# Three heads' gates written by plain scatters, with duplicates summed by VectorE, in a two-layer decoder kernel

### What is the reference?

```python
def chunk(xc):
    q = (xc @ w_q).reshape(ch, PEER_HEADS, 2, half)            # 8 heads
    s = jnp.einsum('thpd,hpnd->thpn', q, sub_keys)             # 128 sub-keys on each side
    v1, i1 = lax.top_k(s[:, :, 0], PEER_TOPK)                  # 16
    v2, i2 = lax.top_k(s[:, :, 1], PEER_TOPK)
    cand = (v1[..., :, None] + v2[..., None, :]).reshape(ch, PEER_HEADS, PEER_TOPK * PEER_TOPK)
    vals, ci = lax.top_k(cand, PEER_TOPK)
    e = (take_along_axis(i1, ci // PEER_TOPK) * N_KEYS + take_along_axis(i2, ci % PEER_TOPK))
    g = jax.nn.softmax(vals, axis=-1)
    u = u_tab[e]                                               # 16384 experts of width 1024
    act = jax.nn.gelu(jnp.einsum('td,thkd->thk', xc, u)) * g
    return jnp.einsum('thk,thkd->td', act, v_tab[e])
```

### What was edited?

Heads 0, 1 and 2 are written with plain DMAs instead of head 0 alone, each head after the one before has landed. So that a later plain write loses nothing, VectorE keeps the experts and gates of the earlier heads, compares each new expert with the up to 32 earlier ones of its token, and adds the equal ones' gates to the value that is written; the factor `plain` is 1 in heads 0 to 2 and 0 after them, while the comparison runs in every head. Head 0 now has eight u tiles like the others, and the loop runs over heads 0 to 6.

```diff
-R0 = 4
-G0 = R0 + (PH - 1) * RT
+G0 = PH * RT
+PLAIN = 3
+NE = (PLAIN - 1) * TOPK
...
     def scatter(self, pool, gmat, to, gates, h):
-        if h == 0:
-            for j in range(HW):
+        if h > 0:
+            pool.wait_ge(self.scattered.sem, self.scattered.base + 16 * HW * h)
+        if h < PLAIN:
+            for j in range(h * HW, (h + 1) * HW):
                 pool.indirect_dma_start(place, bass.IndirectOffsetOnAxis(ap=to[:, j:j + 1], axis=0), gates[:, j:j + 1], None
                                         ).then_inc(self.scattered.sem, 16)
             return
-        pool.wait_ge(self.scattered.sem, self.scattered.base + 16 * HW * h)
...
+        before = gm[:].rearrange("p b a t -> p (b a t)")[:, 0:2 * TD * HK].rearrange("p (c t n) -> p c t n", c=2, t=TD)
+        same = flat[:, 2 * D:2 * D + HW * NE].rearrange("p (t k n) -> p t k n", t=TD, k=TOPK)
...
             queries(0)
-            head(0, True, first=True)
-            with pe.Fori(1, PH - 1) as h:
+            with pe.Fori(0, PH - 1) as h:
                 head(h, True)
             head(PH - 1, False)
...
+                dve.memset(before, 0.0)
+                dve.memset(plain[:, 0:PLAIN], 1.0)
+                dve.memset(plain[:, PLAIN:PH], 0.0)
...
             def give(h):
...
+                dve.tensor_tensor(same, bc(at[:, 0:TD, :].unsqueeze(3), [P, TD, TOPK, NE]),
+                                  bc(before[:, 0, :, 0:NE].unsqueeze(2), [P, TD, TOPK, NE]), ALU.is_equal)
+                dve.drain()
+                dve.tensor_tensor(same, same, bc(before[:, 1, :, 0:NE].unsqueeze(2), [P, TD, TOPK, NE]), ALU.mult)
+                dve.drain()
+                dve.tensor_reduce(again[:].rearrange("p t k -> p (t k)"), same.rearrange("p t k n -> p (t k) n"), AX.X, ALU.add)
+                dve.tensor_copy(before[:, 0, :, here], at[:, 0:TD, :])
...
-                dve.tensor_tensor(gates[:, bass.ds(h * HW, HW)].rearrange("p (t k) -> p t k", t=TD), share[:, 0:TD, :],
-                                  bc(total[:, 0:TD].unsqueeze(2), [P, TD, TOPK]), ALU.mult).then_inc(given.sem, 1)
-                dve.drain()
+                dve.tensor_tensor(before[:, 1, :, here], share[:, 0:TD, :], bc(total[:, 0:TD].unsqueeze(2), [P, TD, TOPK]), ALU.mult)
+                dve.drain()
+                dve.scalar_tensor_tensor(out=gates[:, bass.ds(h * HW, HW)].rearrange("p (t k) -> p t k", t=TD), in0=again[:],
+                                         scalar=plain[:, bass.ds(h, 1)], in1=before[:, 1, :, here], op0=ALU.mult,
+                                         op1=ALU.add).then_inc(given.sem, 1)
+                dve.drain()
...
-                low(4, 2)
+                up.low(dve, h * RT + (GT + 4), 0)
...
                 keys_of(1)
                 give(h)
-                low(7, 3)
+                up.low(dve, h * RT + (GT + 7), 1)
```

More of the change, by code:

```diff
@@ L141, in bc @@
     return ap.to_broadcast(shape)
-def tile(h, first=False):
-    return 0 if first else h * RT + (R0 - RT)
 Nsa = namedtuple("Nsa", "proj keys vals gates kc vcp masks")
@@ L1810, in peer @@
         row = k.sb(c, f"ro_row{l}", [P, TOPK])
+        again = k.sb(c, f"ro_again{l}", [P, TD, TOPK])
+        plain = k.sb(c, f"ro_plain{l}", [P, PH])
         wqh, wql = (x[:, 0, :, :].rearrange("p a (c m) -> p a c m", c=DC) for x in (vh, vl))
@@ L1846, in head @@
                         load_queries(h + 1, b)
-                for j in range(R0 if first else RT):
-                    up.load(sp, tile(h, first) + (GT + j), j % GT)
+                for j in range(RT):
+                    up.load(sp, h * RT + (GT + j), j % GT)
                     if not (first and j == 0):
-                        up.keep(sp, zmat, tile(h, first) + (j - 1), (j - 1) % GT)
+                        up.keep(sp, zmat, h * RT + (j - 1), (j - 1) % GT)
                     if more and j == 1:
@@ L1930, in scores, with head @@
                     last.then_inc(scored.sem, 1)
-            def head(h, more, first=False):
-                n = R0 if first else RT
+            def head(h, more):
                 scores(h)
-                for j in range(n):
-                    up.product(pe, tile(h, first) + j, j % GT)
-                    if more and j == n // 2 - 1:
+                for j in range(RT):
+                    up.product(pe, h * RT + j, j % GT)
+                    if more and j == RT // 2 - 1:
                         queries(h + 1)
             queries(0)
-            head(0, True, first=True)
-            with pe.Fori(1, PH - 1) as h:
+            with pe.Fori(0, PH - 1) as h:
                 head(h, True)
@@ L2018, in head @@
                     act.activation(sc[:, b, :, :], pss[:, b, :, :], ACT.Copy).then_inc(s_stored.sem, 1)
-                for j in range(n):
-                    up.gelu(act, tile(h, first) + j, j % GT)
-                    up.high(act, tile(h, first) + (GT + j), j % GT)
+                for j in range(RT):
+                    up.gelu(act, h * RT + j, j % GT)
+                    up.high(act, h * RT + (GT + j), j % GT)
                     if more and j < 2:
                         high_queries(h + 1, j)
-                    if more and j == n // 2 - 1:
+                    if more and j == RT // 2 - 1:
                         keep_queries(h + 1)
-                    if j == n - 2:
+                    if j == RT - 2:
                         exps(h)
@@ L2033, in _ @@
             keep_queries(0)
-            head(0, True, first=True)
-            with act.Fori(1, PH - 1) as h:
+            with act.Fori(0, PH - 1) as h:
                 head(h, True)
@@ L2195, in head @@
                 drop_first_eight(pairs[:2])
-                low(0, 0)
+                up.low(dve, h * RT + GT, 0)
                 if more:
@@ L2199, in head @@
                 drop_first_eight(pairs[2:])
-                low(1, 1)
+                up.low(dve, h * RT + (GT + 1), 1)
                 if more:
@@ L2203, in head @@
                 next_eight()
-                low(2)
+                up.low(dve, h * RT + (GT + 2), 0)
                 candidates()
-                low(3)
+                up.low(dve, h * RT + (GT + 3), 1)
                 drop_best_eight()
-                low(4, 2)
+                up.low(dve, h * RT + (GT + 4), 0)
                 next_best_eight()
                 shift(h)
-                low(5)
+                up.low(dve, h * RT + (GT + 5), 1)
                 picks()
                 keys_of(0)
-                low(6)
+                up.low(dve, h * RT + (GT + 6), 0)
                 keys_of(1)
                 give(h)
-                low(7, 3)
+                up.low(dve, h * RT + (GT + 7), 1)
             tokens()
@@ L2223, in _ @@
                 up.low(dve, a, a)
-            head(0, True, first=True)
-            with dve.Fori(1, PH - 1) as h:
+            with dve.Fori(0, PH - 1) as h:
                 head(h, True)
```

### What does the profiler show before the change?

How to read it: one execution, slowest core, us unless ns; L and a number is a source line. 1 busy time by engine, 2 the same in 40 slices (tenths; PEclk the granted TensorE clock), 3 DMA queues, 4 the chain that set the end, 5 groups by cost and what they waited for, 6 DMA issues and landing times. The chain is left out here.

```text
span 3461.3 us, 47416 instructions
## 1 busy us (share of the span) xinstructions
PE 3244.8 (94%) x14962; PEld 2627.5 (76%) x14962; DVE 2058.7 (59%) x4064; ACT 1236.4 (36%) x1853; POOL 1831.6 (53%) x1315
## 2 busy tenths in 40 slices
PE   8777999999996999999698988999999997999998
PEld 6566888888885888888566666888888886888887
DVE  4546676752221888888445646676742222888887
ACT  3433332333442333333324633232332222333333
POOL 0000778887877655554000001778877877555553
PEclk9888999999998999999899998999999998999999
DMA  9412465566666999998841002465666666999997
GB/s 330 171 49 84 118 149 119 134 149 145 143 144 167 329 348 346 353 347 315 300 140 50 1 25 90 120 146 119 136 145 143 145 145 188 353 352 350 353 348 278
DMA packets 386117, 680.91 MB, mean 197 GB/s; under 512 B 134256, under 2 KB 226416, under 8 KB 385776
## 3 DMA queue, kind: packets, MB, share of 16 engines
q1 hardware_dynamic: 191728, 494.73, 42.2%
q0 software_dynamic: 144896, 134.82, 18.4%
q10 hardware_dynamic: 49408, 50.33, 4.4%
HBM read 559.79 MB, written 119.93 MB: 196 GB/s over the span
## 5 line engine op out<-in xcount | busy, mean ns | idle before, releaser
L1710 POOL DMA_INDIRECT gate_matrix<-pe_misc x672 | 1119.9, 1667 | 273.3 <-issue 233.7
L403 PE MATMUL up_ps<-up_hhi,up_hi 128*128 128x512 f32 x2048 | 801.1, 391 | 11.2 <-DVE up_lo L394 11.2
L403 PE MATMUL up_ps<-up_hlo,up_hi 128*128 128x512 f32 x2048 | 799.2, 390 | 0.0
L403 PE MATMUL up_ps<-up_hhi,up_lo 128*128 128x512 f32 x2048 | 799.0, 390 | 0.0
L394 DVE TENSOR_TENSOR up_lo<-up_raw,up_hi 128x1024 fp32r<-128x1024 f32 x256 | 314.0, 1227 | 742.4 <-ACT up_hi L390 733.1
L1958 PE MATMUL ex_psy<-ex_vh,ex_ah 128*128 128x512 f32 x1536 | 603.4, 393 | 52.0 <-DVE ex_al L2261 51.9
L1958 PE MATMUL ex_psy<-ex_vl,ex_ah 128*128 128x512 f32 x1536 | 601.3, 391 | 0.0
L1958 PE MATMUL ex_psy<-ex_vh,ex_al 128*128 128x512 f32 x1536 | 600.9, 391 | 0.0
L1705 POOL DMA_INDIRECT gate_matrix<-pe_misc x96 | 101.9, 1062 | 854.7 <-DVE pe_misc L2179 826.0
L403 PEld LDWEIGHTS up_ps<-up_hhi,up_hi 128*128 128x128 f32 x2048 | 385.9, 188 | 91.6 <-DVE up_lo L394 12.0
L1720 POOL DMA_INDIRECT ex_gv<-in_v,ga_at x256 | 265.2, 1036 | 351.1 <-DVE x_sb L2240 338.1
(11 more groups left out here) (345 smaller groups left out, 3748.3 us busy)
## 6 DMA issues: line engine op xcount, KB each, us to landing
up_raw<-in_uT SPq DMA_DIRECT2D x256, 512.0 KB
ro_wq<-in_v SPq DMA_DIRECT2D x256, 512.0 KB, 5.6
gelu<-up_z SPq DMA_DIRECT2D x256, 256.0 KB, 2.1
gate_matrix<-ga_at ACTq DMA_DIRECT2D x16, 3072.0 KB, 18.7
pe_misc<-gelu SPq DMA_DIRECT2D x256, 192.0 KB, 5.5
ex_gm<-gate_matrix SPq DMA_DIRECT2D x128, 384.0 KB, 5.6
ro_wq<-in_peer_wq SPq DMA_DIRECT2D x32, 512.0 KB, 4.6
gate_matrix<-pe_misc POOLq DMA_INDIRECT x768
```

What stands on the lines that cost most here:

```text
L403: last = pe.matmul(self.ps[:, a, :], w[:, a, dc, :], h[:, dc, :], start=(dc == 0 and m == 0), stop=(dc == DC - 1 and m == 2))
L1710: pool.indirect_dma_start(place, bass.IndirectOffsetOnAxis(ap=to[:, j:j + 1], axis=0), gates[:, j:j + 1], None, compute_op=ALU.add).then_i ...
```

### How long did it take before?

| | |
|---|---|
| time, median of 3 | 3452.88 us (3451.13 to 3460.58) |
| profiled execution | 3463.49 us, span 3461.3 us |
| busy: PE, DVE, POOL, ACT | 94%, 59%, 53%, 36% |
| mean granted clock of TensorE | 0.967 |
| adding scatter, L1710 (x672) | mean 1667 ns each |
| plain scatter, L1705 (x96) | mean 1062 ns each |
| chain that ended last | POOL 17%, DMA 11%, issue 5%, DVE 3% |

### What was predicted before the run?

TensorE was taken to set the pace through the u products, then wait for the scatters. Gains of 52 and 18 us less 68 of stalls and 2 of clearing came to practically nothing; tilted upward for clock risk: 3457 us, range 3428 to 3500.

### What happened to the run time?

Run time went up by 1.1%.

| | before | after |
|---|---|---|
| median | 3451.85 us (3450.23 to 3460.58) | 3491.01 us (3485.72 to 3493.99) |
| profiled execution, span | 3461.3 us | 3477.8 us |
| busy PE, DVE, POOL | 94%, 59%, 53% | 94%, 62%, 49% |
| mean granted clock | 0.967 | 0.967 |

The ratio is 1.0108 (95% interval 1.0095 to 1.0121): the changed kernel is 39 us slower. The two profiled executions differ by only 16.5 us. The profiled execution of before took 11 us more than the median of its timed ones, that of after 11 us less.

The account below looks back on a forecast made before the run.

Parts of the forecast that it names:

- The wait for the scatters goes, 52 us.: Start of the v stage: scatters end about 45 us earlier, removing TensorE's wait; of 58 us on the path, 52 are gained.
- The stall in the first head goes, 18 us.: First head of each layer: the 5.6 us stall and its clock dip to 0.69 go, 9 us a layer, 18 in all.
- About 6 us more VectorE work, 1.9 us of slack, 34 us of stalls a layer.: Ahead of each head's eighth low part: three passes stall TensorE 4 us in seven heads, 6 us in the last.
- the price of a stall, 68 us in the sum: TensorE's stalls in the heads of both layers: 34 us a layer, 68 in all, subtracted from the gains.
- which would lead to about 3500 us: Slower-side risk: each 4 us stall could drop the clock as the 5.6 us one did; slower had chance 0.38.

### Why was the prediction right in range and wrong in its sum?

**The measured outcome and its cause.** The change made the kernel 39 us slower (ratio 1.0108). The cause is the three passes over 1536 elements that VectorE runs in every head, directly ahead of the low part that TensorE needs for its next u tile. With these passes left out, and nothing else, the kernel took 3395 us (ratio 0.9829). With the same passes moved to where TensorE is on the query products it took 3402 us (0.9836). So they cost about 97 us at the place where they stand and next to nothing at another.

**"The wait for the scatters goes, 52 us."** Right. The prediction had TensorE standing still for 28.1 and 21.5 us at the start of the v stage and restarting partly at half clock. After the change those waits are 1.3 and 1.0 us. The gap between the last u and the first v product fell by 40.8 us in all, and what follows the gap became shorter too: by 5.8 us in the v stage of layer 1, where a second, shorter wait and the restart at a low clock are gone, and by 11.4 us from the first v product of layer 0 to the first u product of layer 1, of which only a part was traced to the same two. The scatters ended 38 us (layer 0) and 43 us (layer 1) earlier relative to the start of the u stage (forecast 45), though the first began 20 us later (forecast 15).

**"The stall in the first head goes, 18 us."** Right: the kernel before had one stall of 5.6 us a layer, in its short first head. Without the passes there is none, and the u stage takes 784.7 us against 793.1 before, 8.4 us a layer.

**"About 6 us more VectorE work, 1.9 us of slack, 34 us of stalls a layer."** Right in mechanism and nearly in size. The way from the placing of the experts to the low part grew from 2.42 to 8.16 us, by 5.7 us. TensorE waited 31.2 us a layer: 5.2 us in the last head and 3.7 us in each of the other seven, which leaves a slack of 2.0 us. A pass took 1.76 us, and the prediction had put the three and what goes with them at about 6 us. The Trainium skill, in "VectorE: DVE Perf Modes", section "The TRN2 errata", gives (N + 151) / 0.96 ns for an fp32 tensor_tensor, an estimate of 1.757 us for 1536 elements; the trace agrees, with 1.76 us for each of the two passes of that kind.

**The term that was mis-sized: the price of a stall, 68 us in the sum, 94 in the traces.** The stalls themselves are 62 us, a little less than the 68 forecast. Behind each, the granted clock falls: after one of the deepest it read 0.50 for 5 us and 0.88 for the next 5, and 12 matmuls ran where 24 fit. The u stage takes 831.9 us with the passes and 784.7 without, 47.2 us a layer, of which 31.2 are waits and 16 the clock and restarts. The prediction knew of this fall, having seen it behind the 5.6 us stall of the kernel before, and priced it as a gain where it would vanish (9 us for a stall of 5.6). For the new 4 us stalls it left the same fall out of the sum and called it a risk "which would lead to about 3500 us". That risk was the case, and the range held because its upper end had been set by it. The kernel before held a stall 1.9 us longer than the new ones, with its price beside it; that should have been the default. The Trainium skill has the pattern in "TensorE: Matmul & The Clock Gate", section "HAM oscillation — how this bites in real kernels": in its example TensorE waits some 3 to 5 us before each tile and starts every tile at the lower clock. The traces agree: around all sixteen stalls of 3.7 and 5.2 us the granted clock fell, to 0.50 to 0.83 in the lowest 5 us window of each. At half the width of the passes seven of the eight stalls of a layer were 1.3 us, the granted clock stayed at 1.00 around them, and the kernel took 3426 us.

**What of the agreement is luck.** The terms of the sum lead to 3453 us, which was raised to 3457 for the clock. With 2 us more behind each of sixteen stalls the sum becomes about 3485, close to the measured 3491. But the traces show only 16.5 of the 39 us: there the stalls cost 94 us, the two gains were 58 and 17 us where 52 and 18 were forecast, and 3 us more were gained elsewhere. That the mended sum meets the timed median is therefore in part chance.

**Where the expected gain went.** The gain is real but hidden. With the passes in place the plain writes of heads 1 and 2 are worth 11 us; without them, 85 us (3480 against 3395). A u stage that is 47 us longer than without the passes gives the scatters 47 us more to finish in, so what was saved there mostly became waiting time of GpSimd, 53 and 65 us for the last GELU tile. The longer first head (eight u tiles instead of four) has its price too: with it, no passes and only head 0 plain, the kernel took 3480 us (ratio 1.0070), since the first gates come later, the u stage is 8 us shorter than before the change and TensorE waits 47.0 and 36.5 us at the start of the v stage.

**What stays open.** The traces show +16.5 us and the timings +39. A second profile of the kernel before gave a span of 3459.9 us with the same stages, so nothing speaks for an odd stage in its first trace. The changed kernel was profiled only once, at the fast end of its executions (3480 of 3480 to 3494); in which stage its other executions lose some 10 us more was not looked into.

### What carries over to other kernels?

Work that is added to an engine off the critical path is priced by its place: ask which instruction behind it another engine waits for, and how much slack that one has. Here 5.3 us of passes in every head cost about 6 us of each head's time at one place and well under 1 us at another. When a stall of some microseconds is forecast for TensorE, look in the trace for a stall of like length and take over the fall of the clock behind it; here that was half as much again as the stall itself, for the new stalls (16 us on 31) as for the old one (2.8 us on 5.6). And a saving in one chain is worth only the wait that it ends: an edit that shortens the chain and also lengthens the other side it is raced against pays for the length and hides its own saving.

### What did the runs show of the hardware?

The granted clock of TensorE answered to the length of a stall, but not in proportion. Read in windows of 5 us over the u stages, it stayed at 1.00 around stalls of 1.3 us (seven a layer, passes at half width). Around stalls of 2.8 us (the last of each layer there) the lowest window read 0.71 and 0.66. Around the fourteen stalls of 3.7 us of the changed kernel the lowest window read 0.50 to 0.83, and around its two of 5.2 us 0.63 and 0.54. Added up over all windows of a layer's u stage, what the clock fell short of 1.00 comes to about 17 us in the changed kernel, an estimate from two-digit readings of which a part lies within the stalls themselves. It is near the 16 us that the u stage lost beyond its waits, so the clock can account for nearly all of them. For twelve of the fourteen stalls of 3.7 us the shortfall was 1.7 us, no more than for those of 2.8 us; the other two lost 3.4 us, as did the two of 5.2 us. So in the u stage the passes at full width cost 47 us a layer, and at half width 16.
